# Differential attention two units ahead, with the second modulation gate computed inside its stage

## The diff under test

The two broadcast slices of the second gate (jobs 10 and 11, 4 MB of weights) leave "prepare": their loads are issued at the start of "window", their 16 matmuls run in "diff" between the scores of the first three units, into the banks that the transposes and values use later. In "diff" a unit's two maps lie packed in three banks instead of four, so two units have scores in PSUM at once, and the matmuls of the two maps (32 rows of the array each) are issued alternately; the score of a unit is issued two units ahead. The division by the first sum moves from the weights to the output of a block, so one pass of VectorE over 768 columns goes; the transposes use one bank in two parts, and ScalarE does both copies. Squares and their sums are taken block by block.

```diff
 prepare:
-  ada = Modulation(core, s, (6, 7, 8, 9, 4, 5, 10, 11), ...)
+  ada = Modulation(core, s.sem, (6, 7, 8, 9, 4, 5), ...)
-  for i in range(4):
-      ada.products(pe, 4 + i, PS[:, 4 + i, :], lambda k: core.silu_c[:, k, 0:1].to_broadcast([P, P]))
+  for i in range(2):
+      ada.wide(pe, 4 + i, PS[:, 4 + i, :])
   ada.turn_rows(pe, 0)
-  for i in range(4):        # DVE: gates = PS + bias row
+  for i in range(2):
 window_attention, sync engine:
+  lead.feed(sp)             # 4 loads of 1 MB, then the fill of 33 x 512 KB as before
 differential_attention:
+  brow = s.sb("bias_row", [P, D]); sp.dma_start(brow[:], b_ada[5D:6D] ...)
+  sp.wait_ge(late.used, 4)
   core.weights.feed(sp, upto)
 PE:
 def score(u):
-    for i in range(2):
-        if u: pe.wait_ge(exped, 2 * (u - 1) + i + 1)
-        matmul(PS[:, 2 * i, :], q, kT[part, h // 2, 0:S], tile_position=pos)
-        matmul(PS[:, 2 * i + 1, 0:2 * P], q, kT[part, h // 2, S:keys], tile_position=pos).then_inc(scored, 1)
+    if u >= 2:
+        pe.wait_ge(exped, 2 * (u - 1))
+    at = 3 * (u % 2)
+    for i, bank, c0, k0, n in ((0, 1, 0, S, 2 * P), (1, 2, 0, 2 * P, S), (0, 0, 0, 0, S), (1, 1, 2 * P, 0, 2 * P)):
+        part = slice(64 * (h % 2) + 32 * i, 64 * (h % 2) + 32 * i + 32)
+        if i and bank == 1:
+            pe.wait_ge(shared, u + 1)
+        mm = matmul(PS[:, at + bank, c0:c0 + n], qT[part, ...], kT[part, h // 2, k0:k0 + n], tile_position=...)
+        if not i and bank == 1:
+            mm.then_inc(shared, 1)
+    mm.then_inc(scored, 1)
 score(0)
+score(1)
+late.wide(pe, 0, PS[:, 6, :])
+score(2)
+late.wide(pe, 1, PS[:, 7, :])
 for u in range(len(units)):
-    if u + 1 < len(units): score(u + 1)
-    turn_weights(u)                # 6 transposes into banks 4 and 5
+    if 2 < u + 2 < len(units): score(u + 2)
+    turn_weights(u, 0, 4)          # bank 6; waits weighed u + 1, copied 2u
     if u: values(u - 1)
+    turn_weights(u, 4, 6)          # bank 6 again; waits copied 2u + 1
 values(len(units) - 1)
 ACT:
-for u: wait maxed u + 1, weighed u;     exps(u); copy(u - 1)
+exps(0); exps(1)
+for u: copy of 4 parts(u); exps(u + 2) [waits maxed u + 3]; copy of 2 parts(u)
 DVE:
-for u: max(u); copy of 2 parts(u - 1); wait exped(u);
-       rd = 1 / den; lr = rd[1] * lam; wt = pr[0] * rd[0]; wt += pr[1] * lr
+top(0); top(1); weigh(0); gate(0)
+for u: top(u + 2); weigh(u + 1); (u == 0: gate(1)); (h == 1 and b: drain(b - 1))
+  weigh: ratio = lam * den[0] / den[1]; pr[0] += pr[1] * ratio
+  drain: o = PS * (1 / den[0]); squares and sums of this block
-squares and sums of all 16 units at the end
```

More of the change, by code:

```diff
@@ L498, in setup @@
             s.sem(x) for x in ("loaded", "x_loaded", "silued", "modded", "turned", "drained"))
-        ada = Modulation(core, s, (0, 1, 2, 3), s.sb("modulation_rows", [2, 2048])[:])
+        ada = Modulation(core, s.sem, (0, 1, 2, 3), s.sb("modulation_rows", [2, 2048])[:])
         gains = [t["g_mix"][0], t["g_ffn"][0], t["g_final"], t["norm_mix_2"][0], t["norm_mix_2"][1],
@@ L550, with __init__ @@
 class Modulation:
-    def __init__(self, core, s, jobs, row_sb):
+    def __init__(self, core, sem, jobs, row_sb=None):
         self.core, self.jobs, self.row_sb = core, jobs, row_sb
         self.slots = core.weights.plain
-        self.landed = [s.sem(f"ada_landed_{i}") for i in range(2 * RING)]
-        self.used, self.rows_ready, self.summed = (s.sem(x) for x in ("ada_used", "ada_rows_ready", "ada_summed"))
+        self.landed = [sem(f"ada_landed_{i}") for i in range(2 * min(RING, len(jobs)))]
+        self.used = sem("ada_used")
+        if row_sb is not None:
+            self.rows_ready, self.summed = sem("ada_rows_ready"), sem("ada_summed")
     def feed(self, sp):
@@ L578, in row, with wide @@
         self.products(pe, i, self.core.PS[0:2, bank, :], lambda k: self.core.silu_c[:, k, :])
+    def wide(self, pe, i, out):
+        self.products(pe, i, out, lambda k: self.core.silu_c[:, k, 0:1].to_broadcast([P, P]))
     def copy_row(self, act, i, bank, n):
@@ L696, in first_mixers @@
                                                    s.sb("dots", [P, 2]), s.sb("exps", [P, 2]))
-                    ada = Modulation(core, s, (6, 7, 8, 9, 4, 5, 10, 11), y[0:2, 0:2, :].rearrange("p b n -> p (b n)"))
-                    brow = y[:, 2:4, :]
+                    ada = Modulation(core, s.sem, (6, 7, 8, 9, 4, 5), y[0:2, 0:2, :].rearrange("p b n -> p (b n)"))
+                    brow = y[:, 2, :]
                     chain_p, biased, gated = (s.sem(x) for x in ("chain_p", "biased", "gated"))
@@ L728, in _ @@
                             act.dma_start(dst, src, allow_slow_non_contiguous=True).then_inc(loaded, 16)
-                        for i, c0 in enumerate((2 * D, 5 * D)):
-                            act.dma_start(brow[:, i, :], t["b_ada"][0][c0:c0 + D].partition_broadcast(P)).then_inc(biased, 16)
+                        act.dma_start(brow, t["b_ada"][0][2 * D:3 * D].partition_broadcast(P)).then_inc(biased, 16)
                         v0v = v0.rearrange("p (b g) d -> p b (g d)", b=TB)
@@ L782, in _ @@
                         link(nc.vector.tensor_scalar(lam[:, 0:1], lam[:, 1:2], LAMBDA_INIT, -1.0, ALU.add, ALU.mult))
-                        v.wait_ge(biased, 32)
-                        for i in range(4):
-                            half = slice((i % 2) * BANK, (i % 2 + 1) * BANK)
+                        v.wait_ge(biased, 16)
+                        for i in range(2):
+                            half = slice(i * BANK, (i + 1) * BANK)
                             v.wait_ge(ada.used, 2 * (4 + i) + 2)
-                            nc.vector.tensor_tensor(core.gates[:, i // 2, half], PS[:, 4 + i, :], brow[:, i // 2, half], ALU.add).then_inc(gated, 1)
+                            nc.vector.tensor_tensor(core.gates[:, 0, half], PS[:, 4 + i, :], brow[:, half], ALU.add).then_inc(gated, 1)
                         ada.add_bias(v, 24, 0)
@@ L823, in value @@
                 return projc[:, kb - TB, P + 64 * kv:P + 64 * kv + 64]
+            late = Modulation(core, lambda name: core.ctx.enter_context(nc.semaphore("late_" + name)), (10, 11))
             window_attention(core, "window", qT, kT, value, window, lambda b: [(b - 1, 0)] * (b > 0) + [(b + 1, 1)] * (b < TB - 1),
-                             2, consts, nsink, y, fill=[(core.slot_tokens, b) for b in range(MAX_BLOCKS)] + [(core.expert_rows, b) for b in range(E, MAX_BLOCKS + 1)])
-            differential_attention(core, cqT, ckT, proj, projc, lam, gsub, y, outs[0][0] + RING)
+                             2, consts, nsink, y, fill=[(core.slot_tokens, b) for b in range(MAX_BLOCKS)] + [(core.expert_rows, b) for b in range(E, MAX_BLOCKS + 1)], lead=late)
+            differential_attention(core, cqT, ckT, proj, projc, lam, gsub, y, outs[0][0] + RING, late)
             chunk_mlp(core, wsT, vn, ubf, bs, y)
@@ L837, with window_attention @@
 LAMBDA_INIT = 0.8 - 0.6 * math.exp(-0.3 * 0)
-def window_attention(core, name, qT, kT, value, window, masks_of, ctx, masks, nsink, y, fill=None):
+def window_attention(core, name, qT, kT, value, window, masks_of, ctx, masks, nsink, y, fill=None, lead=None):
     nc, PS = core.nc, core.PS
@@ L869, in _ @@
                 sp.wait_ge(slots_cleared, 16 * len(fill))
+                for x in lead.landed:
+                    sp.wait_ge(x, 16)
         def tiles(u):
@@ L1007, in _, with differential_attention @@
             norm(TB - 1)
-def differential_attention(core, qT, kT, proj, projc, lam, gsub, y, upto):
+def differential_attention(core, qT, kT, proj, projc, lam, gsub, y, upto, late):
     nc, PS = core.nc, core.PS
@@ L1016, in differential_attention @@
     units = [(b, h) for b in range(TB) for h in range(4)]
+    pr, wT = (x[:].rearrange("p k n -> p (k n)")[:, 0:n * keys].rearrange("p (u i n) -> p u i n", u=2, n=keys)
+              for x, n in ((core.free, 4), (core.hT, 2)))
     with stage(core, "diff") as s:
-        free = core.free[:].rearrange("p k n -> p (k n)")
-        pr, wt = (free[:, 2 * i * keys:2 * (i + 1) * keys].rearrange("p (a n) -> p a n", a=2) for i in range(2))
-        wT = s.sb("weights_turned", [P, 2, keys])
         o = s.sb("out", [P, TB * 4, 64])
@@ L1023, in differential_attention, with scores @@
         ss, rt, ri = (s.sb(x, [P, TB * 4]) for x in ("sum_squares", "root", "inverse_root"))
[L1024 to L1027, removed]
+        mx, nm = (s.sb(x, [P, 2, 2]) for x in ("max", "neg_max"))
+        den, rd, ratio = s.sb("sums", [P, 2, TB * 4]), s.sb("inverse", [P, 4]), s.sb("ratio", [P, 2, 2])
+        scored, maxed, exped, weighed, turned, copied, pved, chain_v, drained, meaned, rooted, shared = (
+            s.sem(x) for x in ("scored", "maxed", "exped", "weighed", "turned", "copied", "pved", "chain_v",
+                               "drained", "meaned", "rooted", "shared_bank"))
+        def scores(u):
+            return PS[:, 3 * (u % 2):3 * (u % 2) + 3, :].rearrange("p a n -> p (a n)")
```

(112 more changed lines are left out.)

## What the kernel has to compute

```python
mod = jax.nn.silu(c) @ w_ada[l] + b_ada[l]
sh1, sc1, gt1, sh2, sc2, gt2 = jnp.split(mod[:, None, :], 6, axis=-1)
...
x = x + gt1 * y                       # y: the token mixers
x = x + gt2 * hier_moe(h2, ...)

def _diff_core(q1, q2, k1, k2, v, lam):      # 512 queries, 768 keys, 4 heads, dq 32, dv 64
    scale = C_DQ ** -0.5
    p1 = jax.nn.softmax(jnp.einsum('bqhd,bkhd->bhqk', q1, k1).astype(jnp.float32) * scale, axis=-1)
    p2 = jax.nn.softmax(jnp.einsum('bqhd,bkhd->bhqk', q2, k2).astype(jnp.float32) * scale, axis=-1)
    w = p1 - lam * p2
    return jnp.einsum('bhqk,bkhe->bqhe', w.astype(v.dtype), v)

def diff_out(o, gsub, lam_init):
    return (rmsnorm(o, gsub) * (1.0 - lam_init)).reshape(Bn, L, H * dv)
```

## Where the time went without the edit

| | us |
|---|---|
| device time, median of 3 runs (lowest, highest) | 3167.43 (3165.55, 3167.86) |
| the profiled execution, its own time | 3165.11 |
| its span in the profile | 3163.3 |
| PE / DVE / ACT / POOL busy, share of the span | 83% / 46% / 34% / 7% |
| "prepare": first modulation product to its last instruction | 214.1 to 273.6 |
| "turn_qk": PE transposes | 273.9 to 279.1 |
| "diff": first scores, first transposes, last values, last instruction | 361.7, 370.7, 479.7, 486.2 |
| one unit at 415.9: PE scores, transposes, values of the unit before | 2.96, 1.34, 2.59 |
| DVE in a unit: maxima, their scaling, the two maps' scale and subtraction | 1.76, 0.17, 0.62 + 1.02 |
| ACT in a unit: two exponentials with their sums, the copy of 4 of 6 parts | 1.98, 0.58 |
| DVE at the stage's end: squares, their sums | 1.22, 1.22 |

### One profiled run, no edit

How to read it: one execution, slowest core, us unless ns; L and a number is a source line. 1 busy time by engine, 2 the same in 40 slices (tenths; PEclk the granted TensorE clock), 3 DMA queues, 4 the chain that set the end, 5 groups by cost and what they waited for, 6 DMA issues and landing times. The chain is left out here.

```text
span 3163.3 us, 30651 instructions
## 1 busy us (share of the span) xinstructions
PE 2616.7 (83%) x11785; PEld 2112.6 (67%) x11785; DVE 1460.8 (46%) x1892; ACT 1086.6 (34%) x1399; POOL 212.8 (7%) x208
## 2 busy tenths in 40 slices
PE   5799997399992958869579998899785796789988
PEld 1655776377772846758567887777675575678877
DVE  2317564478884254633335562203466333355521
ACT  2112331167772223522323441222333233244411
POOL 0002000100001000000000000040254000000000
PEclk8899758599996965889889999999766898899999
DMA  5147300489993310014012332222100140123322
GB/s 188 54 137 263 111 1 14 162 320 393 392 368 106 100 32 1 1 67 135 28 54 81 93 97 79 92 76 84 56 1 2 67 133 30 54 70 104 94 73 87
DMA packets 249317, 339.86 MB, mean 107 GB/s; under 512 B 14304, under 2 KB 125672, under 8 KB 249192
## 3 DMA queue, kind: packets, MB, share of 16 engines
q1 hardware_dynamic: 239280, 313.39, 29.5%
q10 hardware_dynamic: 7608, 16.36, 1.4%
q0 software_dynamic: 2304, 8.39, 0.7%
HBM read 305.60 MB, written 32.51 MB: 107 GB/s over the span
## 5 line engine op out<-in xcount | busy, mean ns | idle before, releaser
L147 DVE TENSOR_TENSOR weight_slots_rounded<-weight_slots,weight_slots_rounded 128x2048 fp32r<-128x2048 f32 (+1 forms) x131 | 292.9, 2243 | 680.2 <-ACT weight_slots_rounded L137 680.2
L383 PE MATMUL psum<-weight_slots_rounded,features_high_rounded 128*128 128x512 f32 (+1 forms) x1600 | 496.1, 393 | 45.9 <-PEq L192 35.2
L137 ACT CAST weight_slots_rounded<-weight_slots 128x2048 fp32r<-128x2048 f32 (+1 forms) x146 | 272.0, 1872 | 731.5 <-DMA weight_slots<-in_ffn_w_down 185.0
L2145 PE MATMUL psum<-features_high_rounded,weight_slots_rounded 128*128 128x512 f32 x1408 | 437.9, 392 | 1.5 <-PEq L192 1.5
L383 PEld LDWEIGHTS psum<-weight_slots_rounded,features_high_rounded 128*128 128x128 f32 x1600 | 304.7, 192 | 109.8 <-issue 47.7
L383 PE MATMUL psum<-weight_slots_rounded,features_low_rounded 128*128 128x512 f32 (+1 forms) x800 | 313.3, 392 | 0.0
L2145 PEld LDWEIGHTS psum<-features_high_rounded,weight_slots_rounded 128*128 128x128 f32 x1408 | 266.9, 190 | 57.8 <-issue 2.0
L2145 PE MATMUL psum<-features_low_rounded,weight_slots_rounded 128*128 128x512 f32 x704 | 276.0, 392 | 0.0
L1424 DVE TENSOR_TENSOR weight_slots_rounded<-weight_slots,experts_weights_high 128x2048 fp32r<-128x2048 f32 x102 | 232.5, 2290 | 55.0 <-ACT experts_weights_high L1357 53.5
L383 PE MATMUL psum<-weight_slots_rounded,ffn_hidden_high 128*128 128x512 f32 x704 | 223.7, 399 | 19.2 <-PEq L192 19.2
L1357 ACT CAST experts_weights_high<-weight_slots 128x2048 fp32r<-128x2048 f32 x102 | 194.2, 1907 | 84.5 <-PE psum L1295 26.3
(11 more groups left out here) (559 smaller groups left out, 4114.9 us busy)
## 6 DMA issues: line engine op xcount, KB each, us to landing
weight_slots<-in_ffn_w_up SPq DMA_DIRECT2D x88, 512.0 KB, 5.2
weight_slots<-in_w_gate SPq DMA_DIRECT2D x34, 1024.0 KB, 9.8
weight_slots<-in_w_up SPq DMA_DIRECT2D x34, 1024.0 KB, 9.8
weight_slots<-in_w_down SPq DMA_DIRECT2D x34, 1024.0 KB, 8.7
weight_slots<-in_w_ada SPq DMA_DIRECT2D x24, 1024.0 KB, 13.1
weight_slots<-in_ffn_w_down SPq DMA_DIRECT2D x20, 1024.0 KB, 5.0
weight_slots<-in_xa_w_kv SPq DMA_DIRECT2D x16, 1024.0 KB, 5.2
weight_slots<-in_hgrn_w_in SPq DMA_DIRECT2D x16, 1024.0 KB, 5.2
```

The lines of the kernel that those rows point to most:

```text
L137: self.nc.scalar.copy(self.hi(n, shape), self.raw(n, shape)).then_inc(self.rounded, 1)
L147: eng.tensor_tensor(self.lo(n, shape), self.raw(n, shape), self.hi(n, shape).bitcast(F32), ALU.subtract).then_inc(self.split, 1)
L383: mm = nc.tensor.matmul(core.PS[:, 4 * half + b, 0:cols], a, wt, start=k == 0 and i == 0, stop=k == last_k and i == 2)
L2145: mm = nc.tensor.matmul(bank(m, g), wt, a[:, k, :], start=k == 0 and x == 0, stop=k == KT - 1 and x == 2)
```

## Forecast, written ahead of the run

It took the shared-bank loop and TensorE at clock 0.50 to bind "diff" alike (6.89 us a unit). Sixteen units in 64 us instead of 109, after a later start, and a 1.7 us shorter stage end gave -35 us: 3134, range 3122 to 3174.

## Measured

Run time stayed within half a per cent, up by 0.3%.

The changed kernel takes 3179.03 us, median of 20 runs (3166.65 to 3186.31). In the same comparison the kernel before takes 3167.75 us (3163.08 to 3174.73). The ratio is 1.003, 95% interval [1.002, 1.004]: 11 us slower. The profiled execution of the changed kernel took 3183.14 us, its span is 3181.3 us, so it is one of the slower of the 20.

The account below looks back on a forecast made before the run.

Parts of the forecast that it names:

- "prepare" gives nothing: "prepare": TensorE sheds 13.9 us, stage ends some 3 us earlier, transposes at the lower clock take that back; net 0.
- The gate products put the first transposes of the attention near 382: Start of "diff": gate products cost 14 to 18 us, about 6 in earlier waits; first transposes near 382, not 370.7.
- The clock rises with the gate products: "diff": dense gate products should raise TensorE's clock from 0.50, as the dense products of "prepare" did by 220 us.
- It then holds: "diff" after the gate products: clock stays up, so sixteen units take 64 us where they took 109.
- At the higher clock a unit takes 4.0 us: "diff" loop with the clock held: 4.0 us a unit from the chain over two units, VectorE next with 3.5.
- The chain over two units: "diff": scores 1.4, maxima 2.0, exponentials 2.0, copy 0.5, transposes and values 2.0; 7.9 us over two units.
- the forecast for a held clock: "diff": values end near 446 instead of 479.7, stage end 1.7 us shorter; -35 us, kernel at 3132 to 3134.
- The strongest way to the other side: "diff": clock falls back to 0.50 after the gate products; kernel ends at 3174 us; 15% given for slower.
- 106 us for the 16 units: "diff" with the clock back at 0.50: 16 units take 106 us behind an 11 us later start.

## Review

### Why the prediction was wrong

The prediction was 3134 us and 64% for faster; measured were 3179.0 against 3167.8 us, ratio 1.003 [1.002, 1.004]. The main cause: TensorE ran the attention at the lower clock, 0.50, as before, so a unit was bound by TensorE's own work and went from 6.89 to 6.79 us only; and onto this came 12 us of gate products that nothing gave back, and 9 us of new waits for one bank.

**"prepare" gives nothing: right in its sum.** Dropping two slices there was forecast to end the stage 3 us earlier and to lose that again because TensorE, idle meanwhile, drops to the lower clock. The attention stage began at 362.1 us instead of 361.7. TensorE was done with its products at about 260, but VectorE came to its gates only at 269.5. The transposes after it began 2.5 us earlier (271.4 instead of 273.9) and took 1.6 us longer, from a clock of 0.50; the rest was lost in the sliding-window attention, which the forecast had not named.

**The gate products put the first transposes of the attention near 382: right.** They came at 383.2, after 9.6 and 7.0 us of products. With these products moved alone, into the old loop, the kernel took 3175.66 us against 3165.67, ratio 1.0027 [1.0015, 1.0038], and the stage after it began 11.0 us later.

**The clock rises with the gate products: right. It then holds: wrong, and this is the step that failed.** It rose to 1.00 at about 370 and fell at 387, after one unit, and the rest of the stage ran at 0.50. I had only the sight of dense products raising the clock, and no row in which work like this loop's held it; in the kernel before, the stage showed TensorE busy throughout at 0.50. That this step carries the result was shown by a run of the changed kernel with more work in it: with VectorE's drain moved ahead of the maxima and one useless 128x512 matmul put into each unit, the clock stayed at 1.00 until the last units of the loop, a unit took 4.52 us, and the kernel took 3143.07 us, ratio 0.9933 [0.9916, 0.9951]. Without that matmul it took 3164.07, and one profile showed both levels in the same loop: 4.52 us a unit at 1.00, and 6.79 us from where the clock had fallen. With both edits and the gate products back in "prepare", the clock stood at 0.50 when the loop began and rose within the first unit with the extra matmul, and the kernel took 3138.29 us, ratio 0.9908 [0.9886, 0.993].

**At the higher clock a unit takes 4.0 us: too short.** It takes 4.52. The chain over two units left out one wait. ScalarE may write the exponentials of unit u + 2 only when the last two transposes of unit u have read the buffer, and these stand behind the values of unit u - 1. Last transposes, two exponentials (1.8 us from the first to the copy), the copy, the first transposes, the values and the last transposes again make a loop over one unit, 4.52 us. With it the forecast for a held clock would have been about 8 us more, near 3142, 25 us under the kernel before; the run with the extra matmul, without the waits for the drain, measured 3143, 23 us under its own runs of the kernel before.

**Missing from the sum: the waits for the single bank of outputs.** Before, two blocks of queries used two banks. Now one bank serves all four, and VectorE drains it behind the maxima of a unit whose scores have only just been written. TensorE waits 3.0 us at each of the three changes of block, 9.1 us in all. With the drain moved ahead of the maxima those waits are gone, and the kernel took 3164.07 us, about 13 us less than the changed kernel when each is set beside its own runs of the kernel before (ratios 0.9998 and 1.003); that is more than the 9.1 us, and in its profile the clock also held for longer.

**The strongest way to the other side was the one that came.** It named the clock that falls back, and a time of 3174 us; its 106 us for the 16 units were 113.7, for the 9.1 us of waits at the bank and 6.79 us instead of 6.6 a unit, less what the first unit gained at the higher clock. Only its chance was set too low: "15% for slower", where the kernel before ran this very mix of work at 0.50 for more than 100 us.

The parts do not add up in the medians: the rebuilt attention alone lost 12 us (3177.58 against 3165.67), the gate products alone 10 us, and both together 11 us. In the profiles, at the first matmul of the stage behind the attention, they nearly do: 5.4 and 11.0 us against 15.7. Beyond its 5.4 us, the rebuilt attention alone lost 4 us of its profile in later stages that no edit touched, and its median is another 3 us longer; why stays open. The changed kernel's 20 runs lie between 3166.65 and 3186.31 us, the four fastest with a mean clock of 0.871 to 0.874, the six slowest with 0.864 to 0.866. That the attention keeps the higher clock for longer in the fast ones is a guess: the one run with a trace, 3183.14 us, is among the slower ones.

A busy TensorE is not enough for the higher clock: in the old loop with the same useless matmul put in, TensorE showed 10.00 of 10 us busy, the clock stayed at 0.50, and the kernel took 3195.31 us against 3168.44, ratio 1.0086 [1.007, 1.0103]. The gate products, on the other hand, had the clock at 0.50 when they began, at 365.1 us, and at 1.00 from about 370 on. The Trainium skill, page "TensorE: Matmul & The Clock Gate", Part 1, says that the default state is throttled and that activity releases the throttle. The start of this stage agrees; the old loop does not, if activity is read as the busy share of the profile, and there the measurement decides.

What stays open is why the same matmul raised the clock in the rebuilt loop and not in the old one. The two loops differ in the looking ahead, in the order in which the two maps' matmuls are issued, and in the order of transposes and values; no run took these apart.

### What to carry to other kernels

Where a loop is bound by TensorE at the lower clock, freeing its order from waits gives almost nothing (here 6.89 to 6.79 us a unit); first ask which clock it will run at, and give a forecast that rests on a held clock only the chance that rows of the same kind of work support. A piece of work moved off a stage where it is hidden gains nothing there, and is paid in full where it lands: look for what ends last in the stage that it leaves. When banks are merged, find where the instruction that frees the bank stands in its engine's order.

### What the runs showed of the hardware

A TensorE without a gap in the trace can stay at 0.50: from 380 to 470 us in the kernel before, of which these are the first and the last 10 us (length, busy time of PE, PEld, DVE, ACT, POOL, then PEclk, DMA share, GB/s),

```profile
380.00:390.00 10.00, 10.00 (x38) 7.68 (x39) 5.67 (x11) 4.36 (x10) 0.00 (x0) 0.50 0.01 2
460.00:470.00 10.00, 10.00 (x43) 8.23 (x41) 6.48 (x10) 3.21 (x7) 0.00 (x0) 0.50 0.00 0
```

and with one more matmul of 128x512 in each unit as well (8.61 us a unit). The sliding-window attention of the same execution shows both levels at the same busy share: from 320 to 360 us TensorE is busy throughout at 1.00, and in the second block, from 1180 to 1230 us, the same function, on other inputs, has it busy throughout at 0.50. The extra matmul in the rebuilt loop, with the drain moved ahead, had the clock at 1.00 until about 442 us, in the loop's last units, and made the kernel 21 us faster (3164.07 to 3143.07) although it adds work. Without it the same loop in the same execution ran at 4.52 us a unit and then at 6.79, with nothing changed but the granted clock, which fell where TensorE had been busy 4.34 of 6 us. The changed kernel spread over 20 us between its 20 runs, where the kernel before spread over 12; that a loop which can run at either level is the reason is not shown.
